# Eight-core hybrid encoder step: first norm, own part's buffers, own pairs' order and closing norm rearranged together

## The chip, the cores and the metric

One Trainium2 chip, all eight cores, one launch. Each core runs the same program on its own data. The metric is device time in microseconds (us) of the slowest core; the kernel before took 967.93 us (median of three runs).

## The reference

One inference step of a one-layer streaming encoder in float32, with 2048 prompt rows and 32 sample rows of width 1024:

```
h = rmsnorm(x) * g1
p = h @ w_in            # attention q, k, v | RWKV-7 r, k, v and three LoRA inputs | two gates
att = sliding-window attention (128 keys, by chunks of 64, with a sink per head)
rw  = RWKV-7 mixing: token shift, data-dependent decay, delta-rule state, group norm, bonus, output gate
x = x + (sum_b sigmoid(gate_b) * (branch_b @ w_branch[b])) @ w_out
x = x + (silu(h2 @ w_gate) * (h2 @ w_up)) @ w_down        # h2 = rmsnorm(x) * g2
y = rmsnorm(x) * gf
```

It returns y for both inputs, the newest keys and values, the RWKV states and the last projected row.

## The kernel before, in words

Every core owns 256 prompt rows and 4 sample rows. The RWKV state at the start of its own rows depends on all earlier rows, so a core first runs a **prefix**: 1792 earlier rows (zeros where there are none) in seven blocks of 256, of which only nine planes of 128 features are projected. Then comes the **own part**: norm F, 20 projection tiles A (14 RWKV planes, 4 of q, k and v), 16 gate tiles G, attention, and the RWKV work of the own rows. Then both branches (Ba, Br), the merge, w_out (W), the feed-forward part (Fg, Fu, D) and the closing norm.

Every float32 matrix product is three fp32r products: each operand is rounded to a high part, and the rest is the low part. So each weight unit of 128 x 1024 is loaded by SP (`raw`), rounded by ScalarE (`wh`), and the rest is taken by VectorE, in part by POOL (`wl`). The prefix keeps its nine weight planes in SBUF (`pw_hi`, `pw_lo`; `pw_raw` lies where `pw_lo` does). A norm takes squares on ScalarE (L1131), three additions on VectorE (L1518), a column sum on TensorE with a matrix of ones (L756), Ln and Exp on ScalarE (L1138, L1140), eight scalings on VectorE (L1507), then `hh` (ScalarE, L1148) and `hl` (VectorE, L1528) in two halves.

RWKV rows go in **pairs** of chunks (128 rows): 14 of the prefix, 2 own, 1 of the sample. A pair has an elementwise part (LoRA product "za", tanh, scan, key norm "kn", decays; own pairs also a bonus "bo", "bv" and an output gate "tg", "gp", "g"), an inverse (packed products u, lk, kb0, tv, kb1, l1 to l4, nt, z, ud, w, e between TensorE and copies on ScalarE and VectorE), and a chain through the state (xv, as, sa, up). The three run one pair behind the other: the elementwise part of pair p+1 lies beside the inverse of pair p and the chain of pair p-1.

The order of all of it is written by hand. Every engine runs several Python generators; each `yield` gives a due time in units of HOP (4 us) from the start of a pair or block, and `run` merges the generators into one program per engine by these times (ties go to the generator named first). `Plan` gives each projection tile its due time (`FILL`, `FIRST_FILL`, `OWN_FILL`, `UNIT_FILL`, `GATE_FILL`) and one of two PSUM banks in turn. `base(p)` is the start of the inverse of pair p, `et(p, s)` lies one pair earlier, `ct(p, s)` one later, `t_own` is the start of the own part. Due times only order a queue; each engine then runs it strictly in order, and waits where a semaphore isn't there yet.

The places that the steps touch: norm tags (`norm_tag`), ScalarE's `norms` (L1131 to L1148), `elementwise` (L1204), `inverse` copies (L1259), attention exp (L1312); VectorE's `norms` (L1518 to L1528), mask copies (L1744), softmax (L1826 to L1855), `residual` (L1633, L1507), `ffn_in` (L1644, L1647); POOL's clears (L1419 to L1421), `rest` (L1474) and `merged_rest` (L1486); SP's `weights` (L671) and `results` (L700). All dense products are at L814.

## Time and profile before

| | us |
|---|---|
| median of 3 runs | 967.93 |
| the runs | 967.93, 987.23, 967.20 |
| the profiled execution | 969.82 |
| its span on the slowest core (core 0) | 968.0 |
| spans of the eight cores | 956.9 to 968.0 |
| TensorE matmul busy in the span | 887.5 (92%) |
| VectorE, ScalarE, POOL busy | 631.1, 522.1, 256.3 |

The span runs from the first to the last instruction of a core; the execution's time holds a little more at both ends. Times of rows are us from the start of the span. PE is TensorE, DVE VectorE, ACT ScalarE, SP the engine that issues the loads. "PEclk" is the share of full speed that TensorE's clock was granted: it has two levels, 1.2 and 2.4 GHz, so 0.75 means that it stood at the lower for half of the stretch. A busy TensorE is not one at its peak, since products are pipelined.

### The profile page before, as it was taken

How to read it: one execution, taken by the hardware profiler on the slowest of the kernel's cores; microseconds unless marked ns; L12 is line 12 of the kernel's file. 1: busy time of each engine (PE TensorE's matmuls, PEld its weight loads, DVE VectorE, ACT ScalarE, POOL GpSimd, SP SyncE). 2: the span in 40 equal slices, each digit the busy share in tenths (PEclk: the TensorE clock that was granted, in tenths of full speed). 3: DMA queues.
4: the chain of work that ended last, by engine and by line, in shares of the span. 5: the costliest groups of instructions: out<-in, count | busy, mean ns of one | idle time of the engine just before them, and what ended most of it. 6: DMA issues, size and time to landing. Idle time of an engine off the chain costs nothing.

```text
span 968.0 us, 38027 instructions; the slowest of 8 cores (956.9 to 968.0 us)
## 1 busy us (share of the span) xinstructions
PE 887.5 (92%) x17317; PEld 810.0 (84%) x17317; DVE 631.1 (65%) x1143; ACT 522.1 (54%) x935; POOL 256.3 (26%) x248
## 2 busy tenths in 40 slices
PE   1989999999999999989999997978989999999996
PEld 0878888888888888878888886866888899999996
DVE  5675566667675576776666666756478777777443
ACT  5563655655556456654656464645455555554441
POOL 0131212323122312222213231310003155555431
PEclk9989999999999999989999997989899999999999
DMA  8210100101001001022223321111237555656661
GB/s 257 77 46 3 47 4 4 48 3 47 4 4 47 3 3 65 3 92 68 89 89 90 95 61 57 58 33 60 72 121 268 163 175 182 188 176 180 181 181 46
DMA packets 30880, 82.13 MB, mean 85 GB/s; under 512 B 3584, under 2 KB 13696, under 8 KB 30592
## 3 DMA queue, kind: packets, MB, share of 16 engines
q1 hardware_dynamic: 30720, 79.70, 26.7%
q8 instruction: 137, 2.24, 1.0%
q14 instruction: 23, 0.19, 0.1%
HBM read 77.98 MB, written 1.80 MB: 82 GB/s over the span
## 4 chain that ended last, share of the span: by engine, by line
PE 74%; DVE 11%; ACT 9%; issue 4%; DMA 1%; POOL 1%; DVEq 0%; SPq 0%; ACTq 0%
PE PS L814 48%; PE PS L847 4%; PE PS L857 3%; PE PS L839 2%; ACT L1096 2%; PE PS L1035 2%; ACT wh L1119 2%; DVE wl L1504 2%; PE PS L890 2%; PE PS L1043 2%; PE PS L868 1%; PE PS L1024 1%; ACT nn L1204 1%; PE PS L982 1%; PE PS L831 1%
## 5 line engine op out<-in xcount | busy, mean ns | idle before, releaser
L1119 ACT ACTIVATE wh<-raw 128x1024 fp32r<-128x1024 f32 (+1 forms) x120 | 125.2, 1044 | 128.9 <-PE PS L814 123.6
L814 PE MATMUL PS<-hh,pw_hi 128*128 128x260 f32 x504 | 159.4, 316 | 8.3 <-DVE hl L1528 6.1
L814 PE MATMUL PS<-hl,pw_hi 128*128 128x260 f32 x504 | 144.8, 287 | 0.0
L814 PE MATMUL PS<-hh,pw_lo 128*128 128x260 f32 x504 | 144.6, 287 | 0.0
L1504 DVE TENSOR_TENSOR wl<-raw,wh 128x1024 fp32r<-128x1024 f32 (+1 forms) x86 | 108.6, 1265 | 53.2 <-ACT wh L1119 52.7
L814 PEld LDWEIGHTS PS<-hh,pw_hi 128*128 128x128 f32 x504 | 97.5, 193 | 17.2 <-issue 9.7
L814 PE MATMUL PS<-h2h,wh 128*128 128x260 f32 x352 | 100.2, 285 | 2.2 <-DVE h2l L1647 2.2
L814 PEld LDWEIGHTS PS<-hl,pw_hi 128*128 128x128 f32 x504 | 97.6, 194 | 2.9 <-issue 2.9
L814 PE MATMUL PS<-h2l,wh 128*128 128x260 f32 x352 | 99.9, 284 | 0.0
L814 PE MATMUL PS<-h2h,wl 128*128 128x260 f32 x352 | 99.7, 283 | 0.0
L814 PEld LDWEIGHTS PS<-hh,pw_lo 128*128 128x128 f32 x504 | 97.4, 193 | 0.0
L814 PE MATMUL PS<-hhf,wh 128*128 128x260 f32 (+2 forms) x288 | 94.1, 327 | 1.1 <-DVE wl L1504 0.7
L1474 POOL TENSOR_TENSOR wl<-raw,wh 128x1024 fp32r<-128x1024 f32 (+1 forms) x34 | 79.3, 2333 | 58.9 <-ACT wh L1119 58.9
L1466 POOL TENSOR_SCALAR tt<-pair,parity 128x256 f32<-128x256 f32 x34 | 33.4, 993 | 223.0 <-DVE pair L1733 223.0
L814 PE MATMUL PS<-hlf,wh 128*128 128x260 f32 (+2 forms) x288 | 85.2, 296 | 0.0
L814 PE MATMUL PS<-hhf,wl 128*128 128x260 f32 (+2 forms) x288 | 85.2, 296 | 0.0
L1096 ACT ACT_TABLE_LOAD x43 | 55.2, 1283 | 28.0 <-DVE nn L1679 25.5
L814 PEld LDWEIGHTS PS<-h2h,wh 128*128 128x128 f32 x352 | 66.7, 190 | 2.5 <-DVE h2l L1647 2.4
L814 PEld LDWEIGHTS PS<-h2l,wh 128*128 128x128 f32 x352 | 66.7, 190 | 0.1
L814 PEld LDWEIGHTS PS<-h2h,wl 128*128 128x128 f32 x352 | 66.8, 190 | 0.0
L1531 DVE SCALAR_TENSOR_TENSOR rw<-PS,cst,rw 128x256 f32<-128x256 f32 x63 | 30.2, 480 | 49.5 <-ACT rw L1160 49.3
L814 PEld LDWEIGHTS PS<-hhf,wh 128*128 128x128 f32 x288 | 55.6, 193 | 6.0 <-issue 2.0
(248 smaller groups left out, 2201.2 us busy)
## 6 DMA issues: line engine op xcount, KB each, us to landing
raw<-w SPq DMA_DIRECT2D x96, 512.0 KB, 3.7
raw<-w_down SPq DMA_DIRECT2D x16, 512.0 KB, 3.9
xr<-xpre SPq DMA_DIRECT2D x7, 1040.0 KB, 5.7
pw_raw<-w SPq DMA_DIRECT2D x9, 512.0 KB, 14.0
raw<-w_down SPq DMA_DIRECT2D x8, 384.0 KB, 3.9
xff<-xfull SPq DMA_DIRECT2D x1, 1424.0 KB, 8.4
xres<-xfull SPq DMA_DIRECT2D x1, 1040.0 KB, 8.5
y<-xres SPq DMA_DIRECT2D x8, 130.0 KB, 1.9
```

What stands on the lines that cost most here:

```text
L814: mm = pe.matmul(PS[:, b, 0:n], wt, mov[:, kk_, c0:c0 + n], start=starts and a == 0, stop=stops and a == 2)
L839: mm = pe.transpose(PS[:, b, 128 * j:128 * j + 128], planes_(j), mat[:, M_ID])
L847: mm = pe.matmul(PS[quarter(q), b, 32 * h:32 * h + 32], lhs[quarter(q), h, :], rhs_[quarter(q), h, :], start=True, stop=True)
L857: mm = pe.matmul(out[quarter(q), :, h, :], lhs[quarter(q), h, :], pair[quarter(q), :, h, :], start=True, stop=True)
L890: mm = pe.matmul(PS[:, bk, PW * j:PW * j + PW], lora[rows, 0, 128 * j:128 * j + 128], x1s(p, 0, rows), start=True, stop=True)
L1035: mm = pe.matmul(PS[half(1 - c), (B_RHS, B_UP)[h // 4], CH * n:CH * n + CH], tt[i][half(r), s, :], rhs[half(r), s, :], start=True, stop=True)
L1096: act.preload_act_table_set(name)
L1119: act.activation(wh[i][:, 0:n], raw[raw_buf[u]][:, 0:n], ACT.Copy).then_inc(hi_done, 1)
L1466: pool.tensor_scalar(tt[p % 2][:, :, 32 * k:32 * k + 32], s1[:, 0], parity[:, k:k + 1], None, ALU.mult).then_inc(iG, 1)
L1474: pool.tensor_tensor(wl[i][:, 0:n], raw[raw_buf[u]][:, 0:n], wh[i][:, 0:n], ALU.subtract).then_inc(lo_done["G"], 1)
L1504: dve.tensor_tensor(wl[i][:, 0:n], raw[raw_buf[u]][:, 0:n], wh[i][:, 0:n], ALU.subtract).then_inc(lo_done["V"], 1)
L1531: return dve.scalar_tensor_tensor(out=out, in0=prev, scalar=cst[:, C_MU + i:C_MU + i + 1], in1=out, op0=ALU.mult, op1=ALU.add)
```

## The change

1. **First norm.** The table for Ln and Exp is loaded before x lands; ScalarE squares four planes and VectorE the other four; 18 products of a zero tile (256 columns, fp32) stand on TensorE ahead of the column sum and 12 behind it; prefix weight planes 5 to 8 are rounded later, behind the evacuation of tiles 0 to 3.
2. **Norm of block 1, pairs 0 and 1.** Ln and the eight scalings come earlier and close together, `hh` and `hl` later (at the start of pair 0's inverse); the tanh of pair 1's LoRA input comes some 50 us of due time earlier; the four mask copies move out of pair 0's inverse.
3. **Own part's layout.** `hhf` and `hlf` lie over the first six `pw_hi` planes, and `raw`, `wh`, `wl` over the first six `pw_lo` planes, so weights of the own part are loaded and rounded, and norm F is rounded, once tile 5 of the last block is done; the first A tile stands at 0.4 and 1.15 HOP instead of 2.4 and 3.6. Later units of A and G are rounded 0.85 us of due time later. POOL's clears and SP's cache load wait for the second `hlf`.
4. **Own pairs.** The second softmax of a pair comes later on VectorE and ScalarE, its transposes ("tr") and value product ("pv") later on TensorE; the copies "ud" and the product z come ahead of it; the gate input (tg, gp) goes behind bv, and the product g waits for gp.
5. **Merge, feed-forward entry, closing norm.** Two of eight `ml` go from POOL to VectorE. `h2h` comes straight from `xres` with the gain as scale, `h2l` from `xres` and `h2h` in one instruction, and `h2f` goes. In the closing norm the last square is added by the column sum, the gain is multiplied in ahead, and the scaling is two products of three planes on VectorE and one of two planes on POOL, stored by three DMAs (SP twice, ScalarE once).

```diff
-EVEN = tuple(0.35 + 11 / 15 * i for i in range(15))
-OWN_FILL = (2.4, 3.6, 4.6, 5.2, 5.8, 6.6, 7.6, 8.6, 9.5, 10.4), EVEN, EVEN
-UNIT_FILL = {"sc": (0.6, 5.3), "vt": (0.65, 5.35), "tr": (3.3, 8.1), "pv": (5.0, 10.4)}
+EVEN = tuple(0.35 + 11 / 14 * i for i in range(14))
+F_PARTS = {"hi": 9.45, "lo": 9.7, "hi1": 10.3, "lo1": 10.6}
+OWN_FILL = (0.4, 1.15, 2.4, 3.6, 4.6, 5.2, 5.8, 6.6, 7.6, 8.6, 9.5, 10.4), EVEN, EVEN
+UNIT_FILL = {"sc": (0.6, 5.3), "vt": (0.65, 5.35), "tr": (3.3, 10.0), "pv": (5.0, 10.95)}
+LAST_PARTS = slice(0, 3), slice(3, 6), slice(6, 8)
+WARM = 18, 12
...
+        self.lead_read = self.done["P", NBLK - 1, 5]
...
+        LEAD = 6
+        at_lead, at_rest = at_lo, at_lo + 4 * LEAD * D
...
+            if b == 1 and part in ("ln", "h"):
+                return base(0) - 2 * TP + {"ln": 3.8, "h": 4.0}[part] * HOP
+            if b == 1 and part in ("hi", "lo", "hi1", "lo1"):
+                return base(0) + {"hi": -0.6, "lo": 0.65, "hi1": 0.45, "lo1": 0.7}[part] * HOP
...
-            return unit_stop[unit_prev[u]] + 0.05 if u >= 2 else plan.tag("A", 0) - 6.0 + 2.0 * u
+            return unit_stop[unit_prev[u]] + (0.9 if u < U_B else 0.05) if u >= 2 else plan.tag("A", 0) - 9.0 + 12.0 * u
-            return hi_tag(u) + 0.7
+            return hi_tag(u) + (1.6 if 2 <= u < U_B else 0.7)
...
-                        sp.wait_ge(dense, plan.before_full)
+                        sp.wait_ge(dense, plan.lead_read)
...
+            def warm():
+                yield 0.1
+                pe.wait_ge(ini, NINI)
+                for i in range(WARM[0]):
+                    pe.matmul(PS[:, B_UP, 0:256], sts[0][:, 0:2].rearrange("p a w -> p (a w)"), flat(sts[0]), start=True, stop=True)
+                yield 0.6
+                for i in range(WARM[1]):
+                    pe.matmul(PS[:, B_UP, 0:256], sts[0][:, 0:2].rearrange("p a w -> p (a w)"), flat(sts[0]), start=True, stop=True)
...
+                        if which == "3":
+                            pe.wait_ge(r_add, 13)
+                            pe.matmul(PS[:, b, 0:n], mat[:, M_ONE], sum2[:], start=True, stop=False)
+                            pe.wait_ge(r_sq, 2 * KD)
+                            pe.matmul(PS[:, b, 0:n], mat[:, M_ONE], sq2[:], start=False, stop=True).then_inc(dense, 1)
...
-                        pe.wait_ge(eV, E_V.at(p, "bv"))
+                        pe.wait_ge(eV, E_V.at(p, "gp"))
...
-                        if i and (m or b == "F"):
+                        if b == "F":
+                            wait_done(act, "P", i - 1, LEAD - 1)
+                        elif i and m:
                             wait_done(act, "P", i - 1, PRE_PLANES - 1)
...
-                    yield et(p, -0.7)
+                    yield et(p, -13.5 if p == 1 else -0.7)
...
-                        yield et(p, 7.0)
+                        yield et(p, 8.45)
                         wait_plane(act, p, 13)
                         tanh_table()
...
-                    yield it(p, 7.3)
+                    yield it(p, 6.95)
                     for q in (1, 3):
                         copy(f"ud{q}", qf[quarter(q)].rearrange("p (b a) w -> p b a w", b=2),
...
-                    yield scores(a, kv, 5.0)
+                    yield scores(a, kv, (5.0, 12.2)[kv])
...
-                    act.activation(h2h[:, k], h2f[:, k], ACT.Copy).then_inc(r_hi, 1)
+                    act.activation(h2h[:, k], xres[:, k], ACT.Copy, scale=cst[:, C_N2 + k:C_N2 + k + 1]).then_inc(r_hi, 1)
...
                 pool.wait_ge(dense, plan.before_full)
+                pool.wait_ge(n_lo, 2 * NBLK + 2)
...
+                pool.tensor_tensor(xres[:, part], xres[:, part], rs2[:].unsqueeze(1).to_broadcast([128, 2, MT]), ALU.mult).then_inc(r_hp, 1)
...
+                    if i == 0:
+                        dve.wait_ge(x_ld, 16)
+                        dve.tensor_tensor(s_[:, KD // 2:], x_[:, KD // 2:], x_[:, KD // 2:], ALU.mult).then_inc(half_sq, 1)
...
-                        yield norm_tag(b, "h") + (0.55 * HOP * k if i else 0)
+                        yield norm_tag(b, "h") + ((0.1 if i == 1 else 0.55) * HOP * k if i else 0)
...
+                    dve.tensor_tensor(xres[:, part], xres[:, part], rs2[:].unsqueeze(1).to_broadcast([128, 3, MT]), ALU.mult).then_inc(r_h, 1)
...
-                    dve.tensor_tensor(h2l[:, k], h2f[:, k], h2h[:, k], ALU.subtract).then_inc(r_lo, 1)
+                    dve.scalar_tensor_tensor(out=h2l[:, k], in0=xres[:, k], scalar=cst[:, C_N2 + k:C_N2 + k + 1], in1=h2h[:, k],
+                                             op0=ALU.mult, op1=ALU.subtract).then_inc(r_lo, 1)
...
-                    yield scores(a, kv, 2.2)
+                    yield scores(a, kv, (2.2, 5.45)[kv])
...
-                    yield scores(a, kv, 6.0)
+                    yield scores(a, kv, (6.0, 12.6)[kv])
```

## Rows read from the trace of the kernel before

**Rows 1.** Waits of TensorE: line, who released it, total us, times, longest.
```profile
PE PS L756 <- DVE sq L1518: 15.2, 1, 15.2
PE PS L973 <- ACT pack L1259: 12.2, 3, 5.5
PE PS L814 <- DVE hl L1528: 6.1, 1, 6.1
PE PS L890 <- ACT kb L1259: 5.8, 6, 2.5
...
PE PS L814 <- DVE h2l L1647: 2.2, 1, 2.2
PE PS L814 <- DVE rw L1531: 2.1, 3, 0.8
```

**Rows 2.** Timeline of the start: start us, us, engine, line, operation, idle before.
```profile
3.31 0.16 DVE L1923 TENSOR_SCALAR ika<-cst 128x4 f32<-128x4 f32 x1
...
9.34 1.28 ACT L1131 ACT_TABLE_LOAD   x1 [9.34 <-DMA xr<-xpre]
...
12.68 2.44 DVE L1518 TENSOR_TENSOR sq<-sq 128x1040 f32<-128x1040 f32 x3 [9.21 <-ACT sq L1131]
...
13.89 2.01 ACT L1109 ACTIVATE pw_hi<-pw_raw 128x1024 fp32r<-128x1024 f32 x2
15.18 1.24 PE L756 MATMUL PS<-sq,mat 128*128 128x260 f32 x2 [15.18 <-DVE sq L1518]
16.91 0.51 ACT L1138 ACTIVATE rs<-rs,bias 128x260 f32<-128x260 f32 x1 [1.02 <-DVE rs L1545]
```

**Rows 3.** Table of stretches: length, busy us of each engine (instructions), clock, DMA.
```profile
22.50:28.50 6.00, 5.99 (x28) 6.00 (x29) 6.00 (x6) 5.92 (x7) 0.59 (x1) 1.00 0.99 325
32.00:38.00 6.00, 6.00 (x50) 6.00 (x51) 2.62 (x4) 2.01 (x2) 0.00 (x0) 1.00 0.01 3
56.00:64.00 8.00, 4.75 (x129) 4.10 (x128) 7.75 (x16) 5.64 (x10) 1.05 (x2) 0.91 0.18 49
64.00:72.00 8.00, 8.00 (x105) 7.82 (x104) 3.56 (x9) 5.44 (x11) 4.31 (x6) 0.66 0.25 87
419.50:449.00 29.50, 23.52 (x532) 20.34 (x533) 17.34 (x31) 19.38 (x35) 7.58 (x11) 0.83 0.29 94
555.00:690.00 135.00, 117.20 (x2795) 98.85 (x2797) 85.33 (x171) 71.39 (x141) 24.73 (x26) 0.90 0.17 53
583.00:596.00 13.00, 7.48 (x92) 5.58 (x79) 8.12 (x16) 5.62 (x11) 2.83 (x3) 0.61 0.16 43
767.00:773.00 6.00, 4.07 (x19) 3.87 (x20) 1.73 (x3) 3.52 (x5) 0.81 (x1) 0.72 0.38 119
```

**Rows 4.** Entry of block 1: second hl, the x loads, product that reads x2.
```profile
59.67 1.23 DVE L1528 TENSOR_TENSOR hl<-xr,hh 128x1040 fp32r<-128x1040 f32 x1
...
xr<-xpre SPq DMA_DIRECT2D x7, 1040.0 KB, 5.7
...
73.90 1.09 PE L857 MATMUL PS<-pair,pack 32*32 32x64 f32 x64
```

**Rows 5.** Timeline of VectorE at the start of the own part.
```profile
424.22 1.64 DVE L1528 TENSOR_TENSOR hlf<-xff,hhf 128x1424 fp32r<-128x1424 f32 x1 [0.61 <-ACT hhf L1148]
```

**Rows 6.** Timeline of ScalarE in the first own pair: softmax exp, copies ud.
```profile
583.64 0.63 ACT L1312 ACTIVATE sm<-sm 128x512 f32<-128x512 f32 x1 [3.45 <-DVE mxs L1826]
...
587.72 0.78 ACT L1259 ACTIVATE pack<-PS 32x256 f32<-32x256 f32 x2
```

**Rows 7.** Timeline of VectorE and POOL at the entry of the feed-forward part.
```profile
765.59 2.37 DVE L1644 TENSOR_SCALAR h2f<-xres,cst 128x260 f32<-128x260 f32 x1
...
765.44 2.37 POOL L1474 TENSOR_TENSOR wl<-raw,wh 128x1024 fp32r<-128x1024 f32 x1 [3.40 <-ACT wh L1119]
```

**Rows 8.** Timeline of the end: scalings on VectorE, stores issued by SP.
```profile
961.70 3.29 DVE L1507 SCALAR_TENSOR_TENSOR xres<-xres,cst,rs 128x260 f32<-128x260 f32 x8 [1.78 <-ACT rs L1386]
...
962.21 3.78 SPq L700 DMA_DIRECT2D y<-xres  x8
```

152 lines of the change are left out of this document (92 added, 60 removed).

## The prediction

> **What bounds the kernel now.** I read the waits of TensorE first, then a table of stretches, then the timeline of every stretch that stood out. TensorE is the bound: where it runs dense it has no gap worth naming, and its waits are few and stand in places that can be named [rows 1]: 15.2 us before its first product and 6.1 us before its first dense one, 12.2 us in three waits for ScalarE copies in the own pairs, most of the 5.8 us for the copy called kb, and 2.2 us at the entry of the feed-forward part. The second loss is its clock: the table shows it at half rate (1.2 instead of 2.4 GHz) for parts of the same stretches [rows 3]. Stretches 32 to 38 us and 22.5 to 28.5 us give the two prices of a dense 260-column product: 6.0/50 = 0.12 us and 6.0/28 = 0.214 us. So the first 28 ran at half rate, though the column of the clock, which has no record there, prints 1.00. A change is worth what it takes from these waits and half-rate stretches; beside dense TensorE work it is worth nothing.
>
> **Start.** Before: x lands, table load from 9.34 (1.28), squares to about 12.6, three additions (12.68, 2.44), column sum at 15.18, logarithm at 16.91, first dense product 6.1 us behind the sum [rows 1, 2]. After: the table is loaded before x lands, ScalarE squares four planes (about 1.0) beside VectorE's four (1040 elements, 1.23 as for the same size in [rows 4]), and the sum could start at 9.3 + 1.2 + 2.4 = 13.0, 2.2 earlier. Two things eat part of it. ScalarE rounds two weight planes between squares and logarithm; before they ran unwaited from 13.89 to 15.9 [rows 2], so the second may have landed as late as 14.9, and the logarithm can't come before 14 to 16. And 18 warming products now stand ahead of the sum. They start behind VectorE's last set-up operation, 3.5 us [rows 2]. Their price is not shown: one fp32 sum of 260 columns is two records in 1.24 us at half rate [rows 2], which with its tail is the upper end; four passes at the dense prices are 0.86 cold and 0.48 warm, which I take. If the rate doubles after 6 us, as it did behind 22.5 us, 7 are cold and 11 warm: 6.0 + 5.3, over at 14.8. I put the sum 1 us, and with it the first dense product 1.5 us, earlier (bounds 0 and 2.2). The 12 behind the sum (5.8 us) lie in the 6.1 us in which TensorE waited anyway, and the 28 dense products that ran cold gain 28 x (0.214 - 0.12) = 2.6. Rounding planes 5 to 8 later lets VectorE free a bank before them: 0.8 [rows 1]. Together 4.9.
>
> The Trainium skill ("TensorE: Matmul & The Clock Gate", Part 1) says that the half rate is the default and that activity of the engine releases it. By that rule warming products count whatever their values, and these are zeros; no row here has zero operands, so the other reading is rival 2.
>
> **Norm of the second block and pair 0.** Here TensorE waited 2.5 us of the 5.8 for kb, and at 64 to 72 us it was busy throughout at 0.66 of its clock: 2.7 lost, 0.7 more at 56 to 64 [rows 1, 3]. After, the eight scalings stand ahead of pair 0's chain, pair 1's tanh and its table load come long before, and the four mask copies that stood between the second hl and the cut leave that place. Each removes a blocker of ScalarE or VectorE, so up to 6 us more could go. But the second hl now stands behind the cuts: it ended at 60.9 [rows 4] and by my count ends about 57.2. SP's load of the next x waits for it: 5.7 to land [rows 4], squares 1.95, then, queued behind them on ScalarE, the squares of pair 1's keys 0.65, an evacuation 0.47, the copy x2 0.38: 66.4 for the product that reads x2. It stood at 73.9 [rows 4]. So 7.5 in all, the 4.9 of the start included, and TensorE waits some 3 us there, which may cost clock: I take 6.5 (bounds 2 and 12).
>
> **Own part's layout.** Before, nothing of the own part could be rounded before the last product of the last block: second hlf from 424.22 to 425.86 [rows 5], TensorE busy 23.5 of 29.5 us between 419.5 and 449, clock 0.83 [rows 3]: 6.0 idle and up to 5.0 of clock. After, hi waits for plane 5 only, weights 0 and 1 are loaded and rounded some 10 us earlier, and the first product of the own part moves ahead of the LoRA product that waited for kb. VectorE then sets the start: scalings done at 418.5, wl 1.2, copy 0.4, hlf 1.7, lerp 0.5, hlf 1.65: 423.9, 2 us earlier; the dense half tile goes where TensorE idled, and the rounding of unit 2 and later comes behind the transposes that blocked it twice. Counted through to the end of the first own tile this is 3.8 us; with the second blocked place 5.5; with some clock 6.5 (bounds 1 and 10). Added waits: POOL's clears wait for hlf, behind them the keys' product of pair 12 and a growth term; I cost them at nothing, as ScalarE squares the keys only behind eight tanh, and up to 3.4 if that cover is gone. SP's cache load waits for hlf too; behind it are weight loads not due yet.
>
> **Own pairs.** Before, ScalarE waits 3.45 us for the second softmax (exp at 583.64), so the copies ud come at 587.72 (0.78) [rows 6], and TensorE idles 5.5 us; 583 to 596 runs at 0.61 [rows 3]. After, z is cut before the softmax, ud follows at about 583.2, and the product stands at 584.1. What is late next: VectorE does z, transpose, softmax front, kt, wl, rt and the copy w one after the other, 0.86 + 2.06 + 0.7 + 1.2 + 0.7 + 0.4 from 582.8, so e waits to about 589; softmax rear 1.9, bv 0.7, chain 0.85, gp 0.2 put g (which now waits for gp; the gate tile, transposes, value product and next pair stand behind) at 592.5. TensorE then has 1.2 + 1.7 + 0.65 + 0.7 + 1.1 to the next pair: 597.9 instead of 601.7. So 3.8 of a 5.5 us wait and its clock stay gone; I take 2.6 for the second pair (its wait was shorter) and 1.6 for the third (1.5): 8.0 (bounds 0 and 17: 12.2 of waits [rows 1] and part of the (1 - 0.90) x 135 = 13.5 of clock [rows 3], less 4).
>
> **Merge and feed-forward entry.** Two of eight remainder products move from POOL to VectorE; they stand before later roundings: 0.2. At the entry TensorE waited 2.2 for h2l of plane 7 [rows 1]; VectorE's h2f is gone, and h2h comes straight from ScalarE. That h2f took 2.37 us because POOL's wl ran from 765.44 to 767.81 [rows 7]. The new h2l reads two SBUF operands; started at 765.8 it waits for the same POOL product and ends at 768.1, 0.8 earlier. With a little of the clock (0.72 over 6 us [rows 3]) 1.0 (bounds 0 and 3.9).
>
> **Closing norm.** The last addition goes (0.4); the gain moves into covered time; two products of three planes (780 elements at 1.23 per 1040: 0.92 each) and POOL's of two (520 of 1024 at 2.37: 1.2) replace eight of 0.41 [rows 8]. Side by side they save 3.29 - 1.85 = 1.4, one after the other 0.2. Rows 7 show VectorE waiting out a POOL product, so I take the serial price. Larger stores may land later than 0.45 us apart; eight issues (3.78 [rows 8]) become three: 0.4. Together 1.0 (bounds 0 and 2.3).
>
> The Trainium skill ("SBUF — State Buffer", Who interferes with whom) says that a VectorE instruction with two SBUF inputs waits out a GpSimd instruction that reads SBUF. This speaks against the split of the closing norm; rows 7 agree for another shape. By the rule this part is worth 1.0, without it 2.3.
>
> **Sum.** 6.5 + 6.5 + 8.0 + 0.2 + 1.0 + 1.0 = 23.2. The profiled execution took 969.82 (span 968.0 and 1.8 around it), so 946.6; it lies 1.9 above the median of the runs, so against 967.93 the forecast is 944.7.
>
> **Rivals.**
> 1. All of it: the next x load is hidden, the VectorE work of the own pairs fits, the clock stays whole: 12 us more, 932.7. For it: VectorE idles in every one of these stretches. Against: each chain has an in-order neighbour.
> 2. Warming does nothing: zeros leave the clock at half. Then 18 x 0.86 = 15.5 put the sum at 19, 12 more put the first dense product at 30.6 instead of 22.5, still cold. That is 8 later instead of 4.9 earlier: 957.6. For it: no row shows zeros. Against: nothing else distinguishes these products from others.
> 3. The waits come back: g and e wait longer for VectorE, half rate stays in the own pairs, and hlf stays the last to end. Own pairs 2 and own start 4 instead of 14.5: 953.2.
> 4. Slower than before: the own pairs fall to half rate altogether. 117 us of work between 555 and 690 [rows 3], less some 10 that already ran at half price, would take 107 more; it decides from the point where over a fifth of it (23 us) does. For it: more and shorter waits among small products, the company in which the clock fell before. Against: the longest waits go. With a third of it lost: 980.
>
> **Numbers.** Forecast 0.55 (own range 937 to 951), rival 1 0.13, rival 2 0.07, rival 3 0.22, rival 4 0.03. 2% (19.4 us: under 948.6, over 987.3) is about what a measurement of this kernel can tell from no change. Under 948.6: rival 1, 0.45 of the forecast's 0.55, 0.04 of rival 3: 0.62. Over 987.3: 0.02. Between: 0.36. The range 931 to 958 leaves out rival 4, the far ends of 1 and some of 2.
>
> **What would show it.** The first dense product at 20.5 to 21.5 with 0.12 us between products from the first on; the product that stood at 73.9 at 65.5 to 67.5, behind a ScalarE wait for x; the own part's first tile ahead of the LoRA product and no half rate at 442 to 449; the wait for the copies ud under 1.5 us in each own pair, and g and e waiting for VectorE instead; one POOL product delaying VectorE in the closing norm. It would be wrong if the sum waits for warming products past 16 us, or if the own stretch keeps a clock of 0.90 or less.

## The result, and the profile after

The changed kernel took 960.5 us (median of 5) against 967.93 of before: the ratio is 0.9924 (95% interval 0.9901 to 0.9946). Measured a second time it was 960.07, ratio 0.9918 (0.9903 to 0.9933). So it gained about 7.5 us, within 2%, where 23.2 were forecast, and 960.5 lies above the range (931 to 958). Some executions, such as 987.23 of before and 973.52 after, fall in a slower state of the chip: ratios and spans leave them out, the times here and below, medians of all, do not (in e3 four of eight are such).

The slowest core differs from run to run by some us, so parts are also compared by the **mean span**: the mean over the eight cores and over the executions compared, 961.8 to 962.9 before (on five chips) and 953.3 after.

Where it came from is told best by stages, as each core passes them. A stage ends at a mark that both kernels have: the first dense product; VectorE's first cut of pair 0, 1, ... 16 (15 is the second own pair, 16 the sample); and the first product of Ba, W, Fg and D. Idle is the sum of TensorE's gaps over 0.1 us; clock is half of the time at the lower rate. Each is the mean of eight cores in the profiled execution.

| stage | before: us, idle, clock | after: us, idle, clock | difference |
|---|---|---|---|
| to first dense product | 23.05, 21.81, 0 | 20.96, 5.04, 0 | -2.1 |
| to pair 0 | 40.00, 5.13, 0.50 | 39.58, 6.20, 2.77 | -0.4 |
| to pair 1 | 43.68, 1.02, 1.85 | 48.58, 5.16, 1.71 | +4.9 |
| to pair 10 | 280.50, 7.57, 0.42 | 278.13, 5.75, 0.21 | -2.4 |
| to pair 12 | 74.73, 6.75, 3.62 | 72.74, 3.32, 0.64 | -2.0 |
| to pair 14 | 88.89, 3.11, 0 | 81.01, 0, 0 | -7.9 |
| to pair 16 | 92.26, 12.52, 8.11 | 91.88, 12.03, 5.33 | -0.4 |
| to Ba | 63.91, 6.60, 2.99 | 68.79, 9.68, 5.33 | +4.9 |
| to D | 182.19, 5.78, 1.49 | 179.17, 3.92, 0 | -3.0 |
| to the end | 73.32, 1.48, 2.40 | 72.36, 0.53, 2.10 | -1.0 |

(In "to pair 12" after holds 27 dense products more, which before did between pairs 12 and 14: about 27 x 0.12 = 3.2 us of work that moved. Before, the clock column holds nothing of the half-rate start, for which there is no record [rows 3].) The sum is -9.4, the difference of the mean spans; the slowest core, which sets the time, gained 7.5 by the medians. Two stages are longer: they gave back 9.8 of 19.2 us. The change aims at nothing in "to pair 10": 2.0 of the 2.4 us gained there are stalls with no releaser (last section), 3.4 us before and 1.4 after. That is luck.

Beside the forecast: to pair 1, 6.5 us shorter were forecast and it is 2.4 longer; from pair 10 to 14, 6.5 were forecast and it is 9.9; from pair 14 to 16, 8.0 and 0.4; to Ba, nothing and 4.9 longer; from Ba to the end, 2.2 and 4.0.

The waits of TensorE after, on its slowest core (profiled execution 959.66 us, span 957.9); the columns are those of [rows 1], the line numbers those of the changed kernel (dense products L847, the products that wait for ud and w, called ud and e here, L1006 and L1015, g L940, x2 L890):

```profile
PE PS L847 <- DVE rw L1580: 7.0, 4, 3.0
PE PS L890 <- ACT pair L1295: 5.1, 2, 4.6
PE PS L847 <- DVE wl L1549: 4.7, 2, 4.1
PE PS L739 <- ACT gates L1226: 3.7, 2, 1.9
...
PE PS L940 <- DVE rwf L1778: 3.4, 2, 1.7
PE PS L1006 <- ACT pack L1295: 3.0, 3, 1.0
...
PE PS L847 <- DVE hl L1577: 2.0, 1, 2.0
PE PS L901 <- issue: 2.0, 1, 2.0
...
PE PS L847 <- DVE hlf L1577: 1.8, 1, 1.8
PE PS L923 <- ACT kb L1295: 1.8, 5, 0.8
...
PE PS L847 <- DVE h2l L1714: 1.4, 1, 1.4
PE PS L1015 <- DVE pair L1847: 1.4, 2, 1.2
```

Beside [rows 1] the waits that were aimed at are gone or small: 15.2 for the column sum is filled by the zeros, ud has 3.0 instead of 12.2, kb 1.8 instead of 5.8, h2l 1.4 instead of 2.2. Three new ones stand on top: 7.0 for rw (the VectorE half of a tile's evacuation, was 2.1), 4.6 for x2, 4.1 for a weight rest wl. The prediction has the second, at some 3 us; the first and the third were in no term and no rival.

The table of stretches, TensorE alone (start:end, length, busy us, records, granted clock, DMA):

```profile
21.50:27.50 6.00, 5.92 (x49) 1.00 0.91 286
...
33.30:41.00 7.70, 4.71 (x43) 1.00 0.00 1
52.00:60.00 8.00, 5.00 (x61) 0.79 0.00 0
71.00:80.00 9.00, 4.39 (x74) 0.81 0.08 28
419.50:449.00 29.50, 26.86 (x657) 1.00 0.24 77
...
688.00:699.00 11.00, 6.92 (x64) 0.84 0.28 79
```

The first row has 49 dense records in 6 us where [rows 3] had 28: with the zeros the clock is up at the first dense product. The own part's start is busy 26.86 of 29.5 us at full clock instead of 23.52 at 0.83. The holes of the new waits are the rows at 33, 52, 71 and 688.

**Start.** ScalarE and the two events that bind it:

```profile
13.68 0.70 PE L786 MATMUL PS<-sq,mat 128*128 128x260 f32 x2
...
14.77 1.06 ACT L1142 ACTIVATE pw_hi<-pw_raw 128x1024 fp32r<-128x1024 f32 x1 [1.07 <-DMA pw_raw<-w]
...
15.74 0.50 ACT L1172 ACTIVATE rs<-rs,bias 128x260 f32<-128x260 f32 x1
...
21.58 0.36 PE L847 MATMUL PS<-hh,pw_hi 128*128 128x260 f32 x1 [2.02 <-DVE hl L1577]
...
33.14 1.94 ACT L1167 ACTIVATE sq<-xr 128x2080 f32<-128x2080 f32 x1 [4.10 <-DMA xr<-xpre]
34.98 0.46 ACT L1196 ACTIVATE rw<-PS,omu 128x256 f32<-128x256 f32 x1
...
35.47 0.48 DVE L1580 SCALAR_TENSOR_TENSOR rw<-PS,cst,rw 128x256 f32<-128x256 f32 x1 [5.17 <-ACT rw L1196]
...
36.01 0.39 PE L847 MATMUL PS<-hh,pw_hi 128*128 128x260 f32 x1 [2.69 <-DVE rw L1580]
```

The column sum stands at 13.68 (15.18 in [rows 2]); the logarithm comes behind the rounding of the second plane, which waits for its load until 14.77. Then TensorE stops at 33.3: ScalarE sits in the squares of the next block, which wait for x, and the evacuation that frees TensorE's bank is queued behind them. This x was asked for 2.1 us earlier than before (at 22.1 instead of 24.2 us, means of the cores) but landed no earlier (32.8 and 32.3): its load took 10.7 instead of 8.2 us.

**Norm of block 1.** VectorE, and then the next x:

```profile
46.65 0.59 DVE L1552 SCALAR_TENSOR_TENSOR xr<-xr,cst,rs 128x260 f32<-128x260 f32 x1
...
48.83 3.23 DVE L1552 SCALAR_TENSOR_TENSOR xr<-xr,cst,rs 128x260 f32<-128x260 f32 x7
...
54.59 0.48 DVE L1580 SCALAR_TENSOR_TENSOR rw<-PS,cst,rw 128x256 f32<-128x256 f32 x1
...
62.86 2.35 DVE L1577 TENSOR_TENSOR hl<-xr,hh 128x1040 fp32r<-128x1040 f32 x2
...
65.24 0.56 SPq L661 DMA_DIRECT2D xr<-xpre  x1
...
72.75 1.94 ACT L1167 ACTIVATE sq<-xr 128x2080 f32<-128x2080 f32 x1 [5.92 <-DMA xr<-xpre]
...
75.89 1.39 PE L890 MATMUL PS<-pair,pack 32*32 32x64 f32 x44 [4.61 <-ACT pair L1295]
```

The scalings now stand ahead of pair 0's chain and, with it, ahead of the evacuation at 54.59, for which TensorE waits 3.0 us. The second hl ends at 65.2, so the load of the next x is issued at 65.24 and the x2 product stands at 75.89: 2 later than in [rows 4], not 7.5 earlier.

**First own pair and gate units**, VectorE with the products that wait for it:

```profile
573.34 0.73 PE L1006 MATMUL PS<-pair,pack 32*32 32x32 f32 x32 [1.00 <-ACT pack L1295]
...
575.98 2.07 DVE L1549 TENSOR_TENSOR wl<-raw,wh 128x1024 fp32r<-128x1024 f32 x1
578.07 0.42 DVE L1847 COPY pair<-PS 32x256 f32<-32x256 f32 x1
...
578.55 0.69 PE L1015 MATMUL PS<-pair,pack 32*32 32x32 f32 x32 [1.16 <-DVE pair L1847]
...
582.05 2.08 PE L940 MATMUL PS<-rwf,lora 128*128 128x128 f32 x8 [1.72 <-DVE rwf L1778]
...
589.66 0.54 PE L901 MATMUL PS<-at,bk 64*32 64x32 f32 x39
...
692.94 1.22 DVE L1549 TENSOR_TENSOR wl<-raw,wh 128x1024 fp32r<-128x1024 f32 x1
...
694.30 0.56 PE L847 MATMUL PS<-hhf,wh 128*128 128x260 f32 x1 [4.08 <-DVE wl L1549]
```

The wait for ud is 1.0 as forecast. Then e and g wait for VectorE, and g itself takes 2.08 instead of 1.16 us: the granted clock is 0.71 from 579 to 584 us and 0.68 to 590. L901 at 589.66 is the next pair's first product. At 694 a gate product waits 4.08 for a weight rest.

**Two SBUF readers side by side**, at the feed-forward entry and in the closing norm:

```profile
758.07 2.37 POOL L1512 TENSOR_TENSOR wl<-raw,wh 128x1024 fp32r<-128x1024 f32 x1 [3.38 <-ACT wh L1152]
...
758.45 2.27 DVE L1714 SCALAR_TENSOR_TENSOR h2l<-xres,cst,h2h 128x260 fp32r<-128x260 f32 x1 [0.58 <-ACT h2h L1429]
...
951.59 2.94 DVE L1707 TENSOR_TENSOR xres<-xres,rs 128x780 f32<-128x780 f32 x2 [1.37 <-ACT rs L1420]
951.63 2.06 POOL L1531 TENSOR_TENSOR xres<-xres,rs 128x520 f32<-128x520 f32 x1 [9.92 <-ACT rs L1420]
```

An h2l of 0.48 us becomes 2.27 beside POOL's product, as h2f did in [rows 7]; the two closing products take 2.94 instead of 2 x 0.92. They and POOL's took turns: the first 0.97 us, POOL's 2.06 instead of the 1.2 worked out, the second 2.05.

### The profile page after: what moved, and what is told of

Its sections match the earlier page's. It is cut to its first block, busy times and chain, and to the rows that moved or that the text cites. A ratio compares the mean times of both kernels' runs of the same rounds, so it can differ in the third digit from the quotient of the medians.

```text
span 957.9 us, 38142 instructions; the slowest of 8 cores (949.2 to 957.9 us)
## 1 busy us (share of the span) xinstructions
PE 894.3 (93%) x17379; PEld 816.9 (85%) x17379; DVE 630.3 (66%) x1139; ACT 518.3 (54%) x934; POOL 256.7 (27%) x247
## 4 chain that ended last, share of the span: by engine, by line
PE 73%; DVE 12%; ACT 7%; DMA 4%; issue 3%; SPq 0%; DVEq 0%; ACTq 0%
PE PS L847 49%; PE PS L880 5%; PE PS L890 3%; PE PS L872 2%; PE PS L1068 2%; ACT L1129 2%; DMA xr<-xpre 2%; PE PS L901 1%; DVE wl L1549 1%; PE PS L1057 1%; PE PS L1076 1%; ACT nn L1240 1%; PE PS L923 1%; DMA pw_raw<-w 1%; ACT wh L1152 1%
## 5 line engine op out<-in xcount | busy, mean ns | idle before, releaser
L847 PE MATMUL PS<-hh,pw_hi 128*128 128x260 f32 x504 | 158.4, 314 | 9.1 <-DVE rw L1580 7.0
L847 PE MATMUL PS<-hh,pw_lo 128*128 128x260 f32 x504 | 143.6, 285 | 0.3 <-issue 0.2
L847 PE MATMUL PS<-hl,pw_hi 128*128 128x260 f32 x504 | 143.7, 285 | 0.0
L847 PEld LDWEIGHTS PS<-hh,pw_hi 128*128 128x128 f32 x504 | 96.2, 191 | 18.5 <-DVE rw L1580 8.3
L847 PE MATMUL PS<-hhf,wh 128*128 128x260 f32 (+2 forms) x288 | 95.9, 333 | 5.9 <-DVE wl L1549 4.1
L847 PE MATMUL PS<-h2h,wh 128*128 128x260 f32 x352 | 99.5, 283 | 1.4 <-DVE h2l L1714 1.4
L847 PE MATMUL PS<-h2h,wl 128*128 128x260 f32 x352 | 99.5, 283 | 0.0
L847 PE MATMUL PS<-h2l,wh 128*128 128x260 f32 x352 | 99.4, 282 | 0.0
L847 PEld LDWEIGHTS PS<-hl,pw_hi 128*128 128x128 f32 x504 | 96.2, 191 | 3.3 <-issue 3.3
L847 PEld LDWEIGHTS PS<-hh,pw_lo 128*128 128x128 f32 x504 | 96.3, 191 | 0.3 <-issue 0.3
L1504 POOL TENSOR_SCALAR tt<-pair,parity 128x256 f32<-128x256 f32 x34 | 33.3, 989 | 220.4 <-DVE pair L1802 220.4
L847 PE MATMUL PS<-hlf,wh 128*128 128x260 f32 (+2 forms) x288 | 86.0, 299 | 0.0
L847 PE MATMUL PS<-hhf,wl 128*128 128x260 f32 (+2 forms) x288 | 85.8, 298 | 0.0
L847 PEld LDWEIGHTS PS<-h2h,wh 128*128 128x128 f32 x352 | 66.1, 188 | 1.7 <-DVE h2l L1714 1.6
L847 PEld LDWEIGHTS PS<-hhf,wh 128*128 128x128 f32 x288 | 56.4, 196 | 11.8 <-ACT gates L1226 4.5
L847 PEld LDWEIGHTS PS<-h2h,wl 128*128 128x128 f32 x352 | 66.3, 188 | 0.0
L847 PEld LDWEIGHTS PS<-h2l,wh 128*128 128x128 f32 x352 | 66.1, 188 | 0.0
```

Source lines behind the costliest of these rows:

```text
L847: mm = pe.matmul(PS[:, b, 0:n], wt, mov[:, kk_, c0:c0 + n], start=starts and a == 0, stop=stops and a == 2)
L1504: pool.tensor_scalar(tt[p % 2][:, :, 32 * k:32 * k + 32], s1[:, 0], parity[:, k:k + 1], None, ALU.mult).then_inc(iG, 1)
```

## The experiments

Each is the changed kernel with the edit shown ("-" is the changed kernel; "..." marks what is left out). "Span" is the mean span (changed kernel: 953.3). e1 to e4, e5 to e8, e9 to e12, e13 to e16 and e17 with e18 ran on a chip each, where before's span was 962.7, 962.2, 961.8, 962.9 and 962.9; a difference of spans across these groups is good to about 1 us. Lengths between marks are means of the eight cores in one profiled execution of each.

**e8: the changed kernel again.**

> The changed kernel itself once more, as the measure for the others of this chip: 0.992.

960.07, ratio 0.9918 (0.9903 to 0.9933), span 953.36.

**e1: part 1 (start) as before.**

```diff
-            run(warm(), product(), elementwise(), inverse(), chain(), outputs())
+            run(product(), elementwise(), inverse(), chain(), outputs())
...
-                    mine = slice(0, KD if i else KD // 2)
-                    act.activation(s_[:, mine], x_[:, mine], ACT.Square).then_inc(n_sq, 1)
+                    act.activation(s_[:], x_[:], ACT.Square).then_inc(n_sq, 1)
```

> The changed kernel with its first part taken back: no products of zeros, the table load behind the squares, all eight planes squared on ScalarE, weight planes 5 to 8 rounded at once; all else as changed. Theory: the start is worth 2.4 us at the first dense product (median of the cores) and 2.6 more by the clock, but TensorE then only waits for the next x, which no engine can bring earlier: its wait at 33 us of 2.69 goes when the start is taken back, the first cut of pair 1 moves by less than 1.5 us, and the ratio to the kernel before stays at 0.992 to 0.994. Rival: the start is worth its 4.9 us to the end; ratio 0.9975.

959.08, ratio 0.9894 (0.9872 to 0.9916), span 952.26. The start brings nothing in this kernel, though at pair 0 it is 1.1 us ahead (60.5 against 61.7). Its first waits are those of [rows 1]:

```profile
PE PS L786 <- DVE sq L1562: 15.2, 1, 15.2
PE PS L847 <- DVE hl L1572: 6.1, 1, 6.1
```

But the wait at 33 us is 1.0 instead of 2.7, and the stage to Ba is 65.1 instead of 68.8 long, some 620 us later: there the changed kernel has a stall of 0.8 to 2.2 us on each core, put down to "issue" (L901, 2.0, in the list above), and this one has none.

**e2: part 2 (norm of block 1) as before; e7: only its Ln, scalings, hh and hl as before.** Tanh of pair 1 and the mask copies stay early in e7.

```diff
-            if b == 1 and part in ("ln", "h"):
-                return base(0) - 2 * TP + {"ln": 3.8, "h": 4.0}[part] * HOP
-            if b == 1 and part in ("hi", "lo", "hi1", "lo1"):
-                return base(0) + {"hi": -0.6, "lo": 0.65, "hi1": 0.45, "lo1": 0.7}[part] * HOP
...
-                        yield norm_tag(b, "h") + ((0.1 if i == 1 else 0.55) * HOP * k if i else 0)
+                        yield norm_tag(b, "h") + (0.55 * HOP * k if i else 0)
```

> The changed kernel with the second part taken back: Ln, the eight scalings, hh and hl of block 1, the tanh of pair 1 and the four mask copies as before. Theory: this part costs about 5 us between the first cuts of pairs 0 and 1, where the changed kernel goes from 2.4 us ahead of the one before to 3.0 us behind (medians of the cores): the eight scalings stand together on VectorE ahead of the bank that TensorE waits for (3.00 us at 52 us, and slow clock behind it), and the second hl stands behind the cuts, so x of block 2 comes later (4.61 us at 71 us). Taken back, the wait at 52 us is under 1 us, the one at 71 us under 2, and the ratio is 0.988 (956 us). Rival: the faster start alone makes these waits, since the x loads set the pace; ratio 0.992, and the waits stay at 2 us or more in sum each.

> The changed kernel with Ln, scalings, hh and hl of block 1 as before, but the tanh of pair 1 and the mask copies left early. Theory: the scalings and the hl are what costs, the tanh and the masks are what helps: the wait for kb stays at 0.8 us (2.5 before), the wait at 52 us falls from 2.3 to 3.0 to under 1, the one at 71 us goes, since x of block 2 is asked for at about 61 and not at 65 us; pair 1's first cut is 5 us earlier than in the changed kernel, 1.5 more than with all of part 2 taken back, and the ratio is 0.986 to 0.987. Rival: the early tanh and its table load sit ahead of an evacuation and of hh, and give back what they save: ratio as with all of part 2 taken back, 0.988.

e2: 958.26, ratio 0.9881 (0.9857 to 0.9906), span 952.1. e7: 954.12, ratio 0.9862 (0.9843 to 0.9881), span 948.8. So the norm's due times alone cost 4.5 us of span, and the rest of the part gains 3.3 (952.1 - 948.8; 2.8 when each is set against before on its own chip): the wait for kb is 2.5 in e2 and 0.9 in e7. The stage to pair 1 is 44.0 and 43.9 us long instead of 48.6.

**e3: the rests of the last gate units as early as before.**

```diff
-            return hi_tag(u) + (1.6 if 2 <= u < U_B else 0.7)
+            return hi_tag(u) + (1.6 if 2 <= u < U_G + 12 else 0.7)
```

> The changed kernel, with only the low part of the last four gate units due as before (0.7 instead of 1.6 behind the high part). On VectorE this moves one product, wl of unit 13 of the gates, ahead of the norm of the second own pair's output (four groups of products). Theory: the wait of 4.08 us at 690 us is that place and nothing else; with the half clock behind it (24 products in 4.38 us instead of 3.1) it costs 5.3, so the ratio is 0.987 (955.2 us), and the wait is under 1 us. Rival: the wait moves on to the output product or to the next gate tile, which wait for the same engine: less than 1.5 us gained, ratio 0.991 to 0.992.

964.53, ratio 0.9882 (0.9849 to 0.9915), span 950.5. The stage to Ba falls from 68.8 to 64.4. The 4.1 us wait is a due time that put wl behind the products of the group norm on VectorE, an edit that the prediction hadn't priced.

**e4: squares of blocks 1 and 2 later on ScalarE.**

```diff
-                return base(0) + {"sq": 2.0, "add": 3.0, "ln": 5.2, "h": 5.6}[part] * HOP
+                return base(0) + {"sq": 3.9, "add": 4.3, "ln": 5.2, "h": 5.6}[part] * HOP
-            return {"ld": max(t + 1.2 * HOP, 8.0), "sq": t + 5.7 * HOP, "add": t + 8.6 * HOP, ...
+            return {"ld": max(t + 1.2 * HOP, 8.0), "sq": t + (7.5 if b == 1 else 5.7) * HOP, "add": t + (9.6 if b == 1 else 8.6) * HOP, ...
```

> The changed kernel, with the squares of blocks 1 and 2 on ScalarE one evacuation later (block 1) and behind two evacuations, two copies and the key norm (block 2), and their additions as far behind. Theory: both waits are one of queue order: ScalarE stands waiting for an x that has not landed (33.12 and 72.72 us), with the evacuation and the copy behind it that TensorE wants. Then the wait of 2.69 at 33 us and that of 4.61 at 71 us both fall under 1 us, and with the clock the ratio is 0.986 (954 us). Rival: the column sum of the next norm or the second hh becomes the wait that ends last, and no more than 2 us are gained; ratio 0.990 to 0.992.

961.45, ratio 0.9925 (0.9902 to 0.9948), span 955.7. The waits at 33 and 71 are gone on cores 2 to 5, and others of the same size stand in their place: 2.0 to 3.6 us for pair 0's tanh at 36, which is queued on ScalarE, and 2.7 to 4.2 for the column sum at 77. The waits of core 3 from 30 to 85 us:

```profile
PE PS L786 <- DVE sq L1567: 4.2, 1, 4.2
PE PS L923 <- ACT rw L1240: 3.6, 1, 3.6
```

Moving the squares alone only changes what is late.

**e5: part 4 (own pairs) as before.**

```diff
-              + ["rt", "bv", "gp"] * full(p) for p in PAIRS})
+              + ["gp", "rt", "bv"] * full(p) for p in PAIRS})
...
-                    yield scores(a, kv, (5.0, 12.2)[kv])
+                    yield scores(a, kv, 5.0)
```

> The changed kernel with its fourth part taken back: second softmax, ud, z, tg, gp, g, tr and pv of the own pairs in the places they had. Theory: this part gives what was forecast for it. From pair 12's first cut to pair 16's the changed kernel is 8.3 us shorter than the one before (means of the cores, 181.2 to 172.9), and nothing else of the change lies in that stretch, so that taken back the stretch is 8 us longer, the three waits for ud are near 5.5, 5.1 and 1.5 us again, and the ratio is 1.000 to 1.002. Rival: half of it comes from the weights rounded ahead in part 3; then 4 us, ratio 0.996.

961.51, ratio 0.993 (0.9914 to 0.9945), span 954.4: the part is worth 1.1 us here, not 8.0. The ud waits are back, and those for e and g (L1015, L940) are gone from its list:

```profile
PE PS L1006 <- ACT pack L1295: 8.8, 3, 4.0
```

Idle in the stage of pairs 12 to 15 is 6.26 us, with part 4 it is 6.33. The wait moved; what is left of the gain is clock (5.1 us lost without part 4, 2.4 with it). The theory was wrong that nothing else of the change lies between pairs 12 and 16: up to pair 14, 81.0 us are needed with and without part 4, where before needed 88.9, so that 7.9 of the 8.3 us come from elsewhere (e6: 88.7, with part 3's buffers as before). From pair 14 to 16 e5 needs 94.1 us, the changed kernel 91.9.

**e6: the buffer layout as before, the later due times kept; e9: all of part 3 as before.** The two differ in the last four lines alone, which only e9 has.

```diff
-        LEAD = 6
-        at_lead, at_rest = at_lo, at_lo + 4 * LEAD * D
...
-                        sp.wait_ge(dense, plan.lead_read)
+                        sp.wait_ge(dense, plan.before_full)
...
-            return unit_stop[unit_prev[u]] + (0.9 if u < U_B else 0.05) if u >= 2 else ...
+            return unit_stop[unit_prev[u]] + 0.05 if u >= 2 else ...
...
-            return hi_tag(u) + (1.6 if 2 <= u < U_B else 0.7)
+            return hi_tag(u) + 0.7
```

> The changed kernel with the buffers of the own part, the places of its first tile and the waits that belong to them as before (the later due times of units 2 to 35 stay). Theory: the layout is worth only the 2.0 us by which the changed kernel is shorter between the first cuts of pairs 10 and 12 (74.73 to 72.74, means of the cores), not the 6.5 of the forecast: the time goes up by 2, ratio 0.9945. Rival: it is worth 6.5, and what hides it is the start, by which the whole own part begins later; ratio 0.999.

> The changed kernel with all of its third part taken back: the buffers and first tile of the own part, and also the due times of units 2 to 35. Theory: the layout proper is worth 6 us, near its forecast of 6.5; the 9.2 that taking it back cost (mean core 962.57 against 953.36) hold 3.2 of two waits that only the old places with the new due times have (1.45 at 518 and 1.78 at 526 us), and the new due times cost 2.8 by the wait at 690 us besides. With both back the mean core is at 962.6 - 3.2 - 2.8 = 956.6 and the ratio 0.994 to 0.995. Rival: the layout is worth the whole 9, and the due times only the 2.8: ratio 0.9975.

e6: 968.67, ratio 1.0005 (0.9982 to 1.0028), span 962.6. e9: 963.39, ratio 0.9957 (0.9937 to 0.9977), span 955.6. From pair 10 to pair 16 e9 needs 251.7 us and the changed kernel 245.6: part 3 brings 6.0 there, close to the 6.5 forecast. But this is a sum of two: 10.2 gained up to pair 14 (164.0 against 153.7) and 4.2 lost from pair 14 to 16 (87.7 against 91.9). It gives 4.0 more back in the stage to Ba (64.8 against 68.8), e3's place. The losses are the later due times: e6, which differs from e9 in them alone, needs 91.9 and 68.8 us in these two stages, less the 2.1 by which it is shorter from pair 10 to 12; in all its span is 7.0 longer. One of the waits that they bring to the own pairs is for a gate's evacuation on ScalarE, 3.7 in the changed kernel's list; in e9 it is

```profile
PE PS L733 <- ACT gates L1218: 1.6, 2, 0.8
```

**e10: e7 and e3 together; e11: also pair 0's tanh and an evacuation ahead of block 1's squares.**

```diff
-            return {"ld": max(t + 1.2 * HOP, 8.0), "sq": t + 5.7 * HOP, ...
+            return {"ld": max(t + 1.2 * HOP, 8.0), "sq": t + (7.5 if b == 1 else 5.7) * HOP, ...
...
-                    yield et(p, -13.5 if p == 1 else -0.7)
+                    yield et(p, -13.5 if p == 1 else -4.5 if p == 0 else -0.7)
```

> The changed kernel with the norm of block 1 in its old places (as in the run before that had the ratio 0.986) and the low parts of the last four gate units due as before (0.988). Theory: the two lie 600 us apart and add: 0.9918 - 0.0056 - 0.0036 = 0.9826, the mean core near 946. Rival: a later wait of the branch products takes over what the second gives; ratio 0.986.

> The two mends, and on ScalarE pair 0's tanh with its table load and one evacuation ahead of the squares of block 1, whose additions stay where they were due. Theory: the wait at 32 to 33 us (2.3 to 4.6 us) is ScalarE standing at the squares for an x that lands at 33 us, with the evacuation and, as the squares' move alone showed, the tanh behind it. With both ahead the wait shrinks to the 1 us or so that the column sum waits for its additions, and the half rate behind it goes: 2 us off, ratio 0.980 to 0.981. Rival: the column sum takes the whole of it, as x is what is late; ratio as with two mends.

e10: 952.35, ratio 0.9864 (0.9819 to 0.9909, wide), span 947.8. e11: 947.24, ratio 0.9796 (0.9777 to 0.9814), span 942.3. With the tanh moved as well, what replaced the wait in e4 is gone: the stage to pair 0 is 37.2 us (39.6).

**e12: e10 and the rests of two gate units 9.0 later, behind gp; e13: all mends (e11 and e12).**

```diff
-            return hi_tag(u) + (1.6 if 2 <= u < U_B else 0.7)
+            return hi_tag(u) + (9.0 if u in (U_G + 4, U_G + 8) else 1.6 if 2 <= u < U_G + 12 else 0.7)
```

> The two mends, and the low part of one gate unit in each own pair (units 4 and 8 of the gates) after gp instead of ahead of the copy w; TensorE needs it only 12 us later. Theory: in the own pairs VectorE's chain from ud to gp sets the end (w copy, softmax, bv, gp); the product of 2.07 us in it (575.98 to 578.04) is the wait of 1.16 for w and the larger part of the 1.72 for gp. Taken out, both fall under 0.6 and each own pair is 2 us shorter, more by the clock: ratio 0.978 to 0.979. Rival: the transposes and the value product behind g, which wait for the softmax, end last; under 1 us in all.

> All mends together: the norm of block 1 in its old places, the low parts of the last four gate units as before, pair 0's tanh and an evacuation ahead of block 1's squares, and the low part of one gate unit in each own pair after gp. Theory: they lie in four places and add; the own-pair mend took 5 to 6 us off, the squares' mend 5: ratio 0.973 to 0.975 (941 to 943 us). Rival: part of the gain of each was clock that comes only once; 0.977.

e12: 944.57, ratio 0.9773 (0.9749 to 0.9798), span 939.3. e13: **943.95, ratio 0.975 (0.9728 to 0.9772)**, span 938.5, faster than before by more than 2%, its interval below the changed kernel's. VectorE in its first own pair, to be set beside the changed kernel's:

```profile
571.63 0.68 DVE L1722 TENSOR_TENSOR rt<-rt,rwf 128x512 f32<-128x512 f32 x1
572.34 0.42 DVE L1843 COPY pair<-PS 32x256 f32<-32x256 f32 x1
...
576.05 0.22 DVE L1774 TENSOR_SCALAR rwf<-rwf 128x128 f32<-128x128 f32 x1
...
578.36 1.22 DVE L1545 TENSOR_TENSOR wl<-raw,wh 128x1024 fp32r<-128x1024 f32 x1
```

The weight rest, 2.07 us in the middle of the chain there, is 1.22 us behind its end here. Product g begins without a wait here (0.9 us in the second own pair) and at full clock:

```profile
577.06 1.16 PE L936 MATMUL PS<-rwf,lora 128*128 128x128 f32 x8
```

The mends don't add up: on e10 the third gave 5.5 us of span, on e12 0.7, or 1.8 beside before on each chip. At pair 0, its own place, it gives 2.6 and 2.4 us (60.9 to 58.3, 60.6 to 58.2); the difference arises later, and why is open; e10's wide interval is part of it. From pair 14 to 16 e12 needs 86.3 us, e10 91.4: there the own pairs' mend is worth 5.0.

**e14 and e15: e13 with part 1 or part 4 as before** (the edits of e1 and e5).

> All mends, with the first part of the change (zero products, table, squares, weight planes) taken back. In the changed kernel itself, taking it back cost nothing (0.9894 against 0.9918). Theory: there the queue in front of block 1's squares took back what the start gave; with that mended the start is worth its first dense product 2.1 us earlier and the 2.6 of clock, at least 3 us: ratio 0.977 or more. Rival: x of block 1, which lands at 32 to 33 us either way, ends last, and the start is worth under 1.5 us: ratio as with all mends.

> All mends, with the fourth part of the change (order in the own pairs) taken back. In the changed kernel itself it was worth 1.1 us (mean core 954.44 against 953.36) of the 8.0 forecast. Theory: its gain was taken back by one product on VectorE ahead of the copy w; with that gone the order is worth 5 to 6 us, the waits for ud are near 4 to 5.5 in the first two own pairs again, and the ratio is 0.979 to 0.981. Rival: the mend helps the old order as much, the order stays worth 1 to 2 us: ratio 0.975 to 0.976.

e14: 947.99, ratio 0.9777 (0.9749 to 0.9804), span 941.2. e15: 952.89, ratio 0.9829 (0.9806 to 0.9852), span 946.0. Among the mends part 4 is worth 7.5 us and the start 2.7, of 4.2 that it has at pair 0 (62.4 against 58.2); e14's stage to Ba is 61.2 against 64.1, which takes the rest back.

```profile
PE PS L1002 <- ACT pack L1291: 10.8, 3, 5.5
```

This is e15's wait for ud; in e13 it is 3.0.

**e16: e13 without the second group of zeros; e17, e18: 24 products of 128 columns, or 18 of 168, in its place.**

```diff
-WARM = 18, 12
+WARM = 18, 0
```

> All mends, without the second group of zero products (the 12 behind the column sum); TensorE then does nothing for some 6 us ahead of the first dense product. Theory: the clock falls in that pause and the first 28 dense products run at half rate again, 0.214 instead of 0.12 us apart: 2.6 us more, of which x of block 1 hides a part; ratio 0.975 to 0.977. Rival: the 18 ahead of the sum are enough, the products stay 0.12 apart, and the time is that of all mends.

> All mends, with the second group of zero products cut in two: 24 of 128 columns in place of 12 of 256. The same zeros in about the same time, but everything behind them stands 12 products (24 records) later in TensorE's program. Theory: the stalls that the waits call issue (0.8 to 2.1 us in the sample pair, with half rate behind them) belong to a number in the instruction stream, since in every run they stand at the same record numbers, 127 apart or a multiple of it, and vanished from the sample pair when the start was taken back (30 products fewer). Then they stand at the same numbers again, 24 records earlier in the work, not at the packed product of the sample pair; the stretch from pair 16 to the branches falls from 64.1 to about 62, and the ratio is 0.972 to 0.974. Rival: they belong to that place of the work (many small products), and stay there: ratio 0.975.

> The same with 18 products of 168 columns in place of 12 of 256: 6 products (12 records) later. Theory: again the same record numbers, so another place in the sample pair; ratio 0.972 to 0.975. Rival: the same place as with all mends; ratio 0.975.

e16: 946.39, ratio 0.9767 (0.9743 to 0.979), span 938.6. e17: 947.8, ratio 0.9785 (0.9759 to 0.9812), span 941.0. e18: 948.82, ratio 0.9787 (0.9767 to 0.9807), span 941.2. The times forecast for e17 and e18 didn't come, though the stalls behaved in part as their theory says (last section); from pair 16 to Ba they need 63.1 and 63.7 us, not 62. e16's mean span is that of e13, so the second group is worth nothing that shows at the end. What it does is seen in the stretch of 22 to 28 us, first in e13, then in e16 (columns as in [rows 3]):

```profile
22.00:28.00 6.00, 6.00 (x53) 6.00 (x52) 5.22 (x6) 3.10 (x5) 0.00 (x0) 1.00 0.98 300
```

```profile
22.00:28.00 6.00, 6.00 (x28) 6.00 (x29) 4.48 (x4) 2.13 (x4) 0.00 (x0) 0.50 0.97 321
```

Without it the clock falls to 1.2 GHz and the dense products cost double, yet pair 0 begins only 0.9 us later: most of what the clock gives is spent in the next wait.

## Why the prediction was wrong

**Start (4.9 forecast).** The mechanism was right: the zeros raise the clock (rival 2 is false), the first dense product comes 2.1 earlier by the mean (1.5 forecast), and the products behind it run at 0.12 us. What failed is "lets VectorE free a bank before them: 0.8". I looked at VectorE's queue and not at ScalarE's. TensorE arrives earlier, x does not (its squares begin at 33.1), and the evacuation stands behind those squares. The saved time became a 2.7 us wait; at pair 0, 2.5 of the 4.9 are left (60.5 against 63.1). e4 and e11 show it from both sides: the bank wait goes when the squares go behind, and the gain comes when tanh goes ahead with it.

**Norm of block 1 (the rest of 6.5).** The step "each removes a blocker" failed. It counted what left its old place and not what it blocks in the new one: seven scalings, 3.23 us, ahead of a chain whose tail holds the evacuation. "By my count ends about 57.2" failed too: the second hl, whose due time lies behind the cuts, ended at 65.2, as the cuts themselves waited for a TensorE that stood at 52 to 55 and then ran at half clock. With the load at 7.5 instead of 5.7 us (5.4 to 7.8 on the eight cores) the x2 product came 9.5 later than forecast. e7 shows the price, 4.5, and e2 against e7 that tanh and masks did help (3.3).

**Own layout (6.5 forecast).** Right in kind, and larger than forecast up to pair 14: 9.9 us, or 10.2 by e9. One of its steps missed: the second hlf ends at 425.2, not at 423.9 (425.9 before), and TensorE waits 1.8 us for it. The rest made up for that: no half rate from 419.5 to 449, the dense half tile where TensorE had idled, and no gap left from pair 12 to 14, where before had 3.1 us. That 6.0 remain at pair 16, near the forecast, is luck: the part's own due times took the rest back.

**Own pairs (8.0 forecast).** 0.4 us came between pairs 14 and 16, 2.2 by e5. This is rival 3, as far as the pairs go: "g and e wait longer for VectorE, half rate stays". In the first pair VectorE's chain itself came out nearly as counted, though its wl took 2.07 and not 1.2 us: behind the ud product, e begins after 5.2 us and g after 8.7, where 4.9 and 8.4 were forecast. The step that failed is "3.8 of a 5.5 us wait and its clock stay gone". Behind g the forecast put 5.4 us to the next pair, at the prices of the full clock; it took 7.6 at half rate (2.08 instead of 1.16 for g, 12 dense products at 0.217). So from the ud product to the next pair's first are 16.3 us on this core (13.8 forecast), and 13.0 in e13's profile; the means of the cores are 15.4 and 12.4. In the second pair the gain was lost ahead of the ud product: it stands 30.9 us behind the pair's first cut, 31.8 before, and 27.7 in e9, which is without the later due times. Take wl out of the chain (e13) and the part is worth 7.5 (e15), near the forecast.

**Later due times of the rests (forecast nothing).** The edit stood in the prediction only as "the rounding of unit 2 and later comes behind the transposes that blocked it twice". In the last gate units it came behind the group norm instead: 2.8 us of span (e3). In the own pairs it cost 4.2 more, and 7.0 of span in all, by e6 against e9, both on the old buffers; how much of that stays on the new ones no run shows apart. This cost was in no term, rival or bound.

**Merge and feed-forward entry (1.2 forecast), closing norm (1.0).** 3.0 from Ba to D, of which 1.5 is the half clock that went, and 1.0. No run takes this part back, so these are the stages' differences and not shown to be its doing alone. The serial price of two SBUF readers held: 2.94 us measured where 2 x 0.92 + 1.2 = 3.04 was worked out. The Trainium skill ("SBUF — State Buffer", Who interferes with whom) says that such a VectorE instruction waits out GpSimd's, and the trace agrees in both places.

**Shape of the error.** The forecast took each wait away and asked what is late next in the same chain. Three of the four big terms were lost in another chain that shares an in-order queue: evacuations behind squares, evacuations behind scalings, copies and products behind weight rests. Rival 2 doubted the zeros, rivals 1 and 3 the next x load, the own pairs and the own start; that the start's gain is spent in the next wait, that the norm's move costs, or that the gate units wait stood in none, so even the slow end of the range was too fast.

## What to carry to other kernels

When an instruction moves in an in-order queue, list what it now stands ahead of and when its own input arrives; the evacuation that frees a bank of the bottleneck engine is the one to look for first. A reordering that shows no gain may be right with one background instruction in its way: here the same part was worth 1.1 us with a weight rest inside the chain and 7.5 with it outside. Optional background work such as rounding weights belongs behind the end of a latency chain, and its due times have to be looked at again wherever that chain changes. And a stage's gain belongs to a part only if a mark stands between it and the next part's: of the 8.3 us from pair 12 to 16, which looked like the own pairs' gain, 7.9 came ahead of pair 14, from the layout.
